# Scheduling the rows of peer_v apart from the rows of peer_u in a two-layer PEER kernel

### Which function is being tuned?

```python
def one_block(xb):                                   # 128 tokens x 1024, float32
    q = (xb @ wq).reshape(n, PEER_HEADS, 2, half)
    s = jnp.einsum('nhpk,pmk->nhpm', q, sub_keys)
    ...                                              # two top-16 stages: e = experts, g = softmax gates
    act = jax.nn.gelu(jnp.einsum('nd,nhkd->nhk', xb, u[e]))
    return jnp.einsum('nhk,nhkd->nd', g * act, v[e])
```

### What does the change do?

Rows of `peer_v` become steps of their own ("vg" for the gather, "v" for the rest). `V_COUNT` says how many of them are done by which row of `peer_u`, with straight lines between: none by row 19, 28 by row 112, 381 by 400, 642 by 661, 670 by 760, 890 by 980, and all but 20 by the last row. Before, it was r - 19 by row r, for every r. Tables of experts and weights keep 10 units of 16 rows where they kept 4 and 2. To have the space, both layers share one tile of small vectors. The matmuls, the gathers, their count and the last 20 rows stay as they were. From the diff:

```diff
-V_LAG, DIAG_LAG = 20, 18
-
-SHARED_ROWS = ((ALL_ROWS - 20, ALL_ROWS),)
+V_LAG, DIAGS_AHEAD = 20, 2
+WEIGHT_UNITS = 10
+
+V_COUNT = ((19, 0), (112, 28), (400, 381), (661, 642), (760, 670), (980, 890), (ALL_ROWS - 1, ALL_ROWS - 20))
+
+SHARED_ROWS = ((ALL_ROWS - 20, ALL_ROWS, 2),)
 
 
 def added_by_dve(row):
-    return row % 2 == 1 and any(a <= row < e for a, e in SHARED_ROWS)
+    if row % BLOCK_ROWS < 4:
+        return False
+    return any(a <= row < e and row % every == every - 1 for a, e, every in SHARED_ROWS)
+
+
+DVE_ROWS = [r for r in range(ALL_ROWS) if added_by_dve(r)]
+SHARED_BLOCKS = {r // BLOCK_ROWS for r in DVE_ROWS}
 
 
 def shared_block(n):
-    return any(a // BLOCK_ROWS == n for a, e in SHARED_ROWS)
+    return n in SHARED_BLOCKS
+
+
+def v_rows_by(r):
+
+    if r >= ALL_ROWS - 1:
+        return min(r - (V_LAG - 1), ALL_ROWS)
+    if r < V_COUNT[0][0]:
+        return 0
+    (r0, n0), (r1, n1) = next((a, b) for a, b in zip(V_COUNT, V_COUNT[1:]) if a[0] <= r < b[0])
+    return min(n0 + (r - r0) * (n1 - n0) // (r1 - r0), r - (V_LAG - 1))
 
...
+def row_slot(r):
+
+    done, now = v_rows_by(r - 1), v_rows_by(r)
+    out = []
+    if V_LAG - V_RING <= r < V_LAG:
+        out += [("vg", r - V_LAG + V_RING)]
+    out += [("vg", j + V_RING) for j in range(done, now) if j + V_RING < ALL_ROWS]
+    out += [("row", r)]
+    for j in range(done, now):
+        out += [("v", j)]
+        if j > 2 and (j - 2) % BLOCK_ROWS == BLOCK_ROWS - 1:
+            out += finish_block((j - 2) // BLOCK_ROWS)
+    if r == ALL_ROWS + V_LAG + 1:
+        out += finish_block(LAYERS * NB - 1)
+    return out
+
+
 def row_steps(first, end):
-
-    out = []
-    for r in range(first, end):
-        out += [("row", r)]
-        past = r - V_LAG - 2
-        if past >= 0 and past % BLOCK_ROWS == BLOCK_ROWS - 1:
-            out += [("fin", past // BLOCK_ROWS), ("st", past // BLOCK_ROWS)]
-    return out
+    return [step for r in range(first, end) for step in row_slot(r)]
+
+
+def finish_block(n):
+    return [("fin", n), ("st", n)]
 
 
 def weave(first, end, mixer):
 
     total = sum(cost(s) for s in mixer)
     out, i, done, n = [], 0, 0.0, end - first
-    for step in row_steps(first, end):
-        out += [step]
-        if step[0] != "row" or step[1] % TOPK == TOPK - 1:
+    for r in range(first, end):
+        out += row_slot(r)
+        if r % TOPK == TOPK - 1:
             continue
-        share = total * (step[1] - first + 1) / n
+        share = total * (r - first + 1) / n
         while i < len(mixer) and done + cost(mixer[i]) / 2 <= share:
             done += cost(mixer[i])
             out += [mixer[i]]
...
-        idx_st = sb("experts", 4 * TOPK, u32)
+        idx_st = sb("experts", WEIGHT_UNITS * TOPK, u32)
         gate_st = sb("gates", 4 * TOPK)
         dots = sb("dots", 2 * TOPK)
         gel = sb("gelu_dots", 2 * TOPK)
-        wgt = sb("expert_weights", 2 * TOPK)
+        wgt = sb("expert_weights", WEIGHT_UNITS * TOPK)
...
-        def of_unit(unit):
-            return slice(unit % 4 * TOPK, (unit % 4 + 1) * TOPK)
+        def of_unit(unit, n=4):
+            return slice(unit % n * TOPK, (unit % n + 1) * TOPK)
+
+        def weight_col(row):
+            return row // TOPK % WEIGHT_UNITS * TOPK + row % TOPK
...
-                col = row // TOPK % 4 * TOPK + row % TOPK
+                col = weight_col(row)
                 g.indirect_dma_start(buffer, None, table,
                                      bass.IndirectOffsetOnAxis(ap=idx_st[:, col:col + 1], axis=0),
                                      ).then_inc(row_in, 16)
@@ -1062,19 +1102,19 @@
                 if r == 0:
                     for row in range(U_RING):
                         row_u(row)
-                v = r - V_LAG + V_RING
-                if 0 <= v < ALL_ROWS:
-                    i, no = v_place[v]
-                    if no:
-                        pool.wait_ge(*v_done(v_turns[i][no - 1]))
-                    elif i >= V_RING:
-                        pool.wait_ge(u_done, ALL_ROWS - U_RING + i - V_RING + 1)
-                    gather(peer_v, v_buffer(v), v_fills(v), v)
                 if r + U_RING < ALL_ROWS:
                     row_u(r + U_RING)
 
+            def v_gather(v):
+                i, no = v_place[v]
+                if no:
+                    pool.wait_ge(*v_done(v_turns[i][no - 1]))
+                elif i >= V_RING:
+                    pool.wait_ge(u_done, ALL_ROWS - U_RING + i - V_RING + 1)
+                gather(peer_v, v_buffer(v), v_fills(v), v)
+
             does = {"nx": norm, "pr": project, "up": queries_up, "kv": keys_up, "us": rope_queries,
-                    "ks": rope_keys_of, "row": expert_row}
+                    "ks": rope_keys_of, "row": expert_row, "vg": v_gather}
...
-                col, at = unit % 2 * TOPK + k, no % DIAGS
+                col, at = weight_col(row), no % DIAGS
                 a_.activation(diags[:, at * P:(at + 1) * P], ident[:, :], ACT.Copy,
                               scale=wgt[:, col:col + 1]).then_inc(diag_ready, 1)
 
@@ -1338,27 +1378,28 @@
                 unit, k = divmod(r, TOPK)
                 if k == 0 and 1 <= unit <= UNITS:
                     gelu(unit - 1)
-                if 0 <= r - DIAG_LAG < ALL_ROWS and not added_by_dve(r - DIAG_LAG):
-                    diagonal(r - DIAG_LAG)
                 if r == 1:
                     gate_exp(1)
                 if k == 10 and unit + 2 < UNITS:
                     gate_exp(unit + 2)
-                past = r - V_LAG
-                if past >= 0 and past % BLOCK_ROWS == BLOCK_ROWS - 1:
-                    n = past // BLOCK_ROWS
-                    if shared_block(n):
-                        return
+
+            def v_row(j):
+
+                for row in range(j + DIAGS_AHEAD if j else 0, min(j + DIAGS_AHEAD + 1, ALL_ROWS)):
+                    if not added_by_dve(row):
+                        diagonal(row)
+                n = j // BLOCK_ROWS
+                if j % BLOCK_ROWS == BLOCK_ROWS - 1 and not shared_block(n):
                     if n:
                         sc.wait_ge(*x_updated.done(("fin", n - 1)))
-                    sc.wait_ge(*summed.done(past))
+                    sc.wait_ge(*summed.done(j))
                     a_.activation(block_sum[:, :], acc[:, :], ACT.Copy).then_inc(sum_copied, 1)
 
...
-                if unit >= 4:
-                    for last in all_v_done((unit - 3) * TOPK - 1):
+                if unit >= WEIGHT_UNITS:
+                    for last in all_v_done((unit - WEIGHT_UNITS + 1) * TOPK - 1):
                         dve.wait_ge(*last)
-                v_.tensor_scalar(idx_st[:, of_unit(unit)], tk["flat"], float(layer * NEXP), None,
+                v_.tensor_scalar(idx_st[:, of_unit(unit, WEIGHT_UNITS)], tk["flat"], float(layer * NEXP), None,
                                  ALU.add).then_inc(idx_ready, 1)
...
+                if unit >= WEIGHT_UNITS:
+                    dve.wait_ge(diag_ready, summed.at(last_by_pe((unit - WEIGHT_UNITS + 1) * TOPK - 1)))
+                v_.tensor_tensor(wgt[:, of_unit(unit, WEIGHT_UNITS)], gel[:, mine], gate_st[:, of_unit(unit)],
                                  ALU.mult).then_inc(weights_ready, 1)
 
...
-                past = r - V_LAG
-                if past >= 0 and added_by_dve(past):
-                    add_row(past)
-                n = past // BLOCK_ROWS
-                if past >= 0 and past % BLOCK_ROWS == BLOCK_ROWS - 1 and shared_block(n):
-                    for last in all_v_done(past):
+
+            def v_row(j):
+                if added_by_dve(j):
+                    add_row(j)
+                if j % BLOCK_ROWS == BLOCK_ROWS - 1 and shared_block(j // BLOCK_ROWS):
+                    for last in all_v_done(j):
                         dve.wait_ge(*last)
                     v_.tensor_tensor(block_sum[:, :], acc[:, :], block_sum[:, :], ALU.add).then_inc(sum_copied, 1)
 
...
-                row = r - V_LAG
-                if 0 <= row < ALL_ROWS and not added_by_dve(row):
-                    n, first = divmod(row, BLOCK_ROWS)
-                    if first == 0 and n:
-                        pe.wait_ge(sum_copied, n)
-                    pe.wait_ge(diag_ready, summed.at(row))
-                    pe.wait_ge(*v_landed(row))
-                    at = (summed.at(row) - 1) % DIAGS
-                    for hf in range(2):
-                        ins = t_.matmul(acc[:, hf * 512:(hf + 1) * 512], diags[:, at * P:(at + 1) * P],
-                                        v_buffer(row)[:, hf * 512:(hf + 1) * 512],
-                                        start=first == 0, stop=row == last_of_pe[n])
-                    ins.then_inc(summed.sem, 1)
                 if k == TOPK - 1 and unit + 3 < UNITS:
                     peer_scores(unit + 3)
+
+            def v_row(row):
+
+                if added_by_dve(row):
+                    return
+                n, first = divmod(row, BLOCK_ROWS)
```

(49 more changed lines are left out.)

### What did one profiled run look like?

The page is one execution under the profiler, slowest core; times in us unless marked ns, Lnnn a source line. Parts: engine busy times, 40 slices in busy tenths (PEclk is TensorE's granted clock), DMA queues, the critical chain, the costliest instruction groups (busy, mean ns, idle before and its releaser), DMA issues.

```text
span 4360.2 us, 37745 instructions
## 1 busy us (share of the span) xinstructions
PE 3546.7 (81%) x10578; PEld 1691.0 (39%) x10578; DVE 2552.8 (59%) x6439; ACT 957.8 (22%) x2479; POOL 2590.7 (59%) x2836
## 2 busy tenths in 40 slices
PE   6798989888887778887877899888888877777776
PEld 3544545444343233433422445443443422222222
DVE  1365557667654555656556555676666556656654
ACT  1222222213121121222112222222222212111110
POOL 0166446666665566766666554566665666666665
PEclk9899999999998999999999999999999999999999
DMA  7587899999999999999999889899999999999998
GB/s 252 210 283 276 295 373 346 357 383 376 347 367 375 404 388 345 350 345 371 385 378 371 298 319 347 334 347 379 377 344 360 367 371 366 372 369 366 374 366 328
DMA packets 472836, 1522.03 MB, mean 349 GB/s; under 512 B 60052, under 2 KB 78776, under 8 KB 472120
## 3 DMA queue, kind: packets, MB, share of 16 engines
q0 software_dynamic: 368640, 1342.34, 81.8%
q1 hardware_dynamic: 103992, 177.28, 11.3%
HBM read 1513.77 MB, written 5.67 MB: 348 GB/s over the span
## 4 chain that ended last, share of the span: by engine, by line
PE 37%; DMA 22%; POOL 18%; issue 13%; DVE 5%; another core or an unknown queue 3%; ACT 1%; SPq 1%; DVEq 0%; POOLq 0%; ACTq 0%
PE expert_sum L2142 20%; POOL expert_rows L1050 17%; DMA expert_rows<-in_peer_v,experts 15%; DMA expert_rows<-in_peer_u,experts 5%; PE work L1901 4%; PE work L2093 3%; PE work L2108 2%; DVE expert_rows L1804 2%; PE work L1844 2%; PE work L2037 1%; PE work L2064 1%; POOL stat_rstd L1000 1%; DMA weight_ring<-in_w_mod 1%; PE work L1873 1%
## 5 line engine op out<-in xcount | busy, mean ns | idle before, releaser
L2142 PE MATMUL expert_sum<-expert_rows,weight_diagonals 128*128 128x512 f32 x5080 | 2503.8, 624 | 599.4 <-DMA expert_rows<-in_peer_v,experts 489.9
L1804 DVE CUSTOM_DVE_ANT_0 expert_rows<-expert_rows,tokens 128x1024 f32<-128x1024 f32 x1280 | 1557.6, 1217 | 973.4 <-DMA expert_rows<-in_peer_u,experts 857.7
L1050 POOL DMA_INDIRECT expert_rows<-in_peer_v,experts x1280 | 1233.2, 963 | 1060.7 <-PE expert_sum L2142 649.3
L2142 PEld LDWEIGHTS expert_sum<-expert_rows,weight_diagonals 128*128 128x128 f32 x5080 | 914.2, 195 | 1848.8 <-issue 1690.3
L1050 POOL DMA_INDIRECT expert_rows<-in_peer_u,experts x1280 | 1222.2, 955 | 448.2 <-issue 352.8
L1334 ACT ACTIVATE weight_diagonals<-ident,expert_weights 128x128 f32<-128x128 f32 x1270 | 444.3, 392 | 639.3 <-PE expert_sum L2142 227.3
L1901 PE MATMUL work<-weight_ring,h_or_mixed 128*128 128x384 f32 (+3 forms) x800 | 252.1, 469 | 4.7 <-DMA weight_ring<-in_w_in 4.7
L1844 PE MATMUL work<-ident,scratch 128*128 128x128 f32 (+1 forms) x782 | 133.3, 292 | 111.8 <-DVE scratch L1434 40.7
L1901 PEld LDWEIGHTS work<-weight_ring,h_or_mixed 128*128 128x128 f32 x800 | 146.6, 194 | 110.0 <-issue 55.3
L1844 PEld LDWEIGHTS work<-ident,scratch 128*128 128x128 f32 (+1 forms) x782 | 100.5, 147 | 209.5 <-issue 79.1
L1273 ACT ACTIVATE scratch<-work,neg_max 128x640 f32<-128x640 f32 (+3 forms) x120 | 77.4, 645 | 424.2 <-DVE neg_max L1595 299.7
(11 more groups left out here) (180 smaller groups left out, 2523.7 us busy)
## 6 DMA issues: line engine op xcount, KB each, us to landing
weight_ring<-in_w_mod SPq DMA_DIRECT2D x24, 2048.0 KB
weight_ring<-in_w_out SPq DMA_DIRECT2D x16, 2048.0 KB
weight_ring<-in_peer_wq SPq DMA_DIRECT2D x16, 2048.0 KB
expert_rows<-in_peer_u,experts POOLq DMA_INDIRECT x1280
expert_rows<-in_peer_v,experts POOLq DMA_INDIRECT x1280
weight_ring<-in_w_in SPq DMA_DIRECT2D x12, 1536.0 KB
weight_ring<-in_w_in SPq DMA_DIRECT2D x4, 2048.0 KB
weight_ring<-in_t_pool SPq DMA_DIRECT2D x4, 2048.0 KB
```

The costliest lines, as they stand in the source:

```text
L1050: g.indirect_dma_start(buffer, None, table, bass.IndirectOffsetOnAxis(ap=idx_st[:, col:col + 1], axis=0),).then_inc(row_in, 16)
L1804: v_.tensor_tensor_reduce(out=u_ring[r % U_RING], in0=u_ring[r % U_RING], in1=tokens[:, :], scale=1.0, scalar=0.0, op0=ALU.mult, op1=ALU.a ...
L2142: ins = t_.matmul(acc[:, hf * 512:(hf + 1) * 512], diags[:, at * P:(at + 1) * P], v_buffer(row)[:, hf * 512:(hf + 1) * 512], start=first = ...
```

### What were the times without the change?

| What | Value |
|---|---|
| Time, median of 3 runs | 4358.12 us (4347.06 to 4359.08) |
| The profiled execution's own time, and its span | 4362.03 us, 4360.2 us |
| TensorE matmuls busy | 3546.7 us (81%) |
| VectorE, GpSimd, ScalarE busy | 2552.8 (59%), 2590.7 (59%), 957.8 us (22%) |
| Bytes moved, mean rate | 1522.03 MB, 349 GB/s |
| of them gathers (both tables) | 1342.34 MB, 2560 gathers |
| Mean granted clock of TensorE | 0.962 |

### What did the forecast say?

DMA was taken to bound the pure row stretches, TensorE the two fronts. The first front saves 117 us, 25 net after its rows are paid back; twice that is 50 us, giving 4308 us, range 4255 to 4370.

### What happened to the run time?

The kernel now needs 2.1% more time.

The kernel with the change takes 4445.82 us (median of 9 runs, 4437.44 to 4462.02), against 4358.35 us for the kernel before (10 runs): 1.0212 times as long, 95% interval 1.0193 to 1.023. The profiled execution took 4444.19 us, its span 4442.4 us.

A forecast was written before the change was run, and what follows sets the result against it.

The forecast's parts named there:

- The price of the catch-up: Later stretches, DMA full: each moved row costs its gather, 1.42 us, so about 92 and 101 us are paid back.
- The fronts are bound by TensorE: Two fronts: TensorE sets their length, a row is 1.96 us of its work; 65 rows fewer save 117 us in the first.
- The busy time left in the first front: First front: without 65 rows about 229 us of TensorE work remain; at a busy share near 0.81 that takes 283 us.
- The way to the other side: Fronts: mixer's waits hold busy share near 0.70, each takes 327 us, saves 73; kernel near 4405 us; slower given 0.13.

### Why was the prediction wrong?

The fronts are the two stretches in which the mixer's steps stand between the rows (rows 19 to 112 and 661 to 760 of `peer_u`); the catch-ups are the later stretches in which the moved rows of `peer_v` are done. The main cause: a row of `peer_v` took 0.87 to 0.89 us off the front that it left, and put 1.46 to 1.56 us on the catch-up where it went. In the first front 65 rows moved out and the front became 56.8 us shorter, 0.87 us for each; in the second 71 rows and 63.3 us, 0.89 us each. In the later stretches, where the memory traffic is full, the same rows lengthened the kernel by 101.1 and 103.7 us, 1.56 and 1.46 us each. 204.8 - 120.1 is +84.7 us; all other stretches together add -2.3 us, and the span of the profiled execution grew by 82.2 (the median time by 87.5). With the old schedule in the new code the time was that of before (ratio 0.9984), so nothing else in the change costs time.

Point by point:

- *The price of the catch-up, 1.42 us for each gather, 92 and 101 us:* right to a tenth. Measured were 101.1 and 103.7 us. The first catch-up was 9 us dearer. It is no pure row stretch: the mixers' steps and weights run through it too, and its memory rate fell from 371 to 366 GB/s. What lowered the rate was not tested.
- *The fronts are bound by TensorE, and a row gone gives back its 1.96 us of TensorE's work but for some idle time, 117 us in the first front:* this is the step that failed. 56.8 us came back. A busy share of 0.885 was read as "TensorE is what the front waits for". But of the 112 us by which the rows' matmuls fell there (180.0 to 68.1), 22 were lost again because TensorE's other work, the mixer's (its busy time less that of the rows), took longer (169.5 to 191.9 us), and 33 became idle time (45.5 to 79 us); 57 are left. In the second front 126 us fell away, 30 and 33 were lost, 63 are left. So only about half of the row work that left came off the length of the fronts. With 118 us of TensorE work (multiplications by zeros) put back into the changed kernel's first front, without gathers, it grew by 30 us. With 75 us of it put ahead of the mixer's waits in both fronts, they grew by 3. With only half of these rows moved, the first 33 and 35 rows gave back 0.90 and 0.94 us each, not 1.96; with no row of `peer_v` left in the fronts, the last 28 gave 0.42 and 0.60.
- *The busy time left in the first front, 229 us at a share of 0.81:* both numbers were off, and both errors made the front look shorter. TensorE was busy for 260 us, at a share of 0.77. The prediction had no term for the clock: the granted clock fell from 0.97 to 0.87 in both fronts, and the rows' own matmul records went from 619 to 741 ns in the first. TensorE's idle time grew from 45.5 (395 - 349.5) to 79 us, 23 us of that ahead of the mixer's transposes.
- *The way to the other side, "the mixer's chain of waits holds the fronts", slower at 4405 us:* this came nearest. It had the direction right, but put each front at 327 us and a busy share of 0.70; measured were 339 and 342 us at 0.77 and 0.79. It was given too small a chance, and its time still counted on 73 us back from each front, where 57 and 63 came.

How much of the missing return is the clock and how much the waits is settled only in bounds. The clock costs TensorE time: with multiplications by zeros in every row step of the fronts that had no row of `peer_v`, it was back at 0.98, and TensorE's other work in the first front took 220 us instead of 260. But more matmuls came with every rise of the clock: the run that brought it to 0.91 and 0.93 by filling waits left the fronts as long as they were, so it is not shown that a full clock alone would shorten them. That the rest is the mixer's chain (product, VectorE or ScalarE, transpose, product) is argued from its waits and not shown: ahead of the transposes they grew from 29.0 to 52.1 and, with no row of `peer_v` left in the front, to 57.9 us, and that front still took 327 us, at a granted clock of 0.77. Shortening that chain was not tried.

The memory tells the same in one line. The first front moved 122 MB in 395 us before (309 GB/s) and 89 MB in 339 us after (263 GB/s). About 33 MB less saved 56 us, and at the catch-up's 370 GB/s the same 33 MB take 89 us. The Trainium skill says in "Perfetto Trace Analysis", section "Identifying Performance Opportunities" (under "Optimization Strategy"), that where the most-contended engine changes over time, interleaving such stretches may help. These runs agree from the other side: the more the row work was taken out of the mixer's stretch, the longer the kernel: by 0.98% with half of the change's rows moved, 2.1% with the change, 3.3% with no row of `peer_v` left in the fronts.

### What carries over to other kernels?

Moving work out of a stretch pays only if the stretch gives back more for each piece than the piece costs where it goes. Price both ends by what the length of the stretch does, not by the busy share of its busiest engine: filler in a chain's waits reads as busy time, and taking it away uncovers the waits. Moving half of the rows already showed both prices, 0.90 to 0.94 us back and 1.48 to 1.52 us paid. Adding work to a busy engine at its waits tells how much room is there: in the changed kernel 75 us more cost 3. Read the clock with it, for about half of those 75 us were paid by TensorE's other work running faster.

### What did the runs show of the hardware that was not expected?

TensorE's granted clock followed the filler. In the first front it was 0.97 with 93 rows of `peer_v`, 0.92 with 60, 0.87 with 28 and 0.77 with none; with none, TensorE needed 232 us for the mixer and a transpose group of 145 records took 34.2 us, against 25.0 with all rows. With multiplications by zeros in place of the rows the clock was 0.98 and that group took 24.7 us. So row work between a mixer's steps also keeps the mixer's own matmuls quick, which the rows' time alone doesn't show.

The trace of the changed kernel shows single falls. From 2592 to 2604 us, in its second front, the granted clock was 1.00, and the four matmul records of a row took 1.98 us; TensorE was busy for 8.5 of these 12 us, with a wait of 2.2 us for ScalarE at the end. From 2604 to 2622 us the clock was 0.53, nearly all of it at 1.2 GHz, and four such records took 3.45 us. The Trainium skill, "TensorE: Matmul & The Clock Gate", section "What's actually happening", puts it as "the default state is throttled, and activity releases the throttle"; the trace agrees in direction, by the numbers above, at the two levels of 1.2 and 2.4 GHz.
